# Transposed x stored by tile, a first tile in halves, and setup work moved behind the first rotation, in an eight-core two-layer encoder step

## What was changed

The host stores the transposed x tile by tile, so that one partition's part of a tile (1,024 numbers) lies in one piece; the first tile is loaded, split and used in two halves. The second projection's last four chunks are issued ahead of the first turn. On VectorE the setup of gains and masks goes from the prologue to the end of step 0, and the scaling of the rotation from the end of the step before to just ahead of its use; on ScalarE the squaring of x goes from the start of `prepare` in step c (for tile c+2) to the end of step c (for tile c+1). The weight rows of the second head are spread over steps 2 to N-1 instead of 0 to N-1. The rotation tables of tiles 1 to N-1 come in one transfer, later in the prologue, and the third x tile is loaded in the prologue.

```diff
@@ -211,6 +212,8 @@
 
             h1 = c // N + 1
             a, b = (ITEMS * s // N for s in (c % N, c % N + 1))
+            if h1 == 1 and N >= 4:
+                a, b = (ITEMS * max(s - 2, 0) // (N - 2) for s in (c % N, c % N + 1))
             return [n for n in range(ITEMS * h1 + a, ITEMS * h1 + b) if n % ITEMS < KC or h1 < HEADS]
 
         def own_before(c, parity):
@@ -244,8 +247,13 @@
 
             def load_xT(p):
                 at = rows(p)
-                wait(sp, x_lo, p - 1)
-                sp.dma_start(xraw[:, p % 2, :, :], dram["xT"][:, at].rearrange("(k p) n -> p k n", p=P)).then_inc(xT_loaded[p % 2], 16)
+                wait(sp, x_lo, p if p >= 2 else 0)
+                sp.dma_start(xraw[:, p % 2, :, :], dram["xT"][at, :].rearrange("p (k n) -> p k n", k=KC)).then_inc(xT_loaded[p % 2], 16)
+
+            def load_first_xT():
+                for half, loaded in enumerate((xT_loaded[0], x0_loaded)):
+                    sp.dma_start(xraw[:, 0, 4 * half:4 * half + 4, :], dram["xT"][rows(0), 512 * half:512 * half + 512]
+                                 .rearrange("p (k n) -> p k n", k=4)).then_inc(loaded, 16)
 
             def load_xin(p):
                 wait(sp, xsquared, p - 1)
@@ -258,8 +266,8 @@
                              .rearrange("p (b n) -> p b n", b=STREAMS)).then_inc(vc_loaded, 16)
 
             def prologue():
-                load_xT(0)
                 sp.dma_start(ga[:], dram["norm_a"]).then_inc(ga_loaded, 16)
+                load_first_xT()
                 sp.dma_start(consts["small"][:], dram["small"]).then_inc(ga_loaded, 16)
                 for n in range(4):
                     load_item(n)
@@ -269,8 +277,8 @@
                 sp.dma_start(ident, dram["ident"]).then_inc(turn_loaded, 16)
                 for n in range(4, KC):
                     load_item(n)
-                for p, t in enumerate(role.tiles[1:], 1):
-                    sp.dma_start(cs[:, p, :], dram["cs"][:, t * 96:(t + 1) * 96]).then_inc(cs_loaded, 16)
+                if N > 2:
+                    load_xT(2)
                 load_xin(1)
                 sp.dma_start(sub[:], dram["subln"]).then_inc(small_loaded, 16)
                 sp.dma_start(lam4, dram["lam"].rearrange("p (a n) -> p a n", a=2)).then_inc(small_loaded, 16)
@@ -278,6 +286,8 @@
                 sp.dma_start(masks[:, 2 * P:], dram["mask_k"][:, 0:MASK_K]).then_inc(masks_loaded, 16)
                 if role.shared:
                     sp.dma_start(block_add[:], dram["block_add"]).then_inc(masks_loaded, 16)
+                t = role.tiles[1]
+                sp.dma_start(cs[:, 1:N, :], dram["cs"][:, t * 96:(t + N - 1) * 96].rearrange("p (t n) -> p t n", n=96)).then_inc(cs_loaded, 16)
                 for n in range(KC, ITEMS):
                     load_item(n)
                 if role.sample:
@@ -285,7 +295,8 @@
 
             def step(c, proj, mid, late, tail):
                 if c + 2 < N:
-                    load_xT(c + 2)
+                    if c:
+                        load_xT(c + 2)
                     load_xin(c + 2)
                 if proj:
                     for n in items_in(c):
@@ -319,8 +330,10 @@
         def _(pe):
             def project(c, part):
                 for kc in part:
-                    if c < N and kc == 0:
-                        pe.wait_ge(x_lo, c + 1)
+                    if c == 0 and kc in (0, 4):
+                        pe.wait_ge(x_lo, 1 + kc // 4)
+                    elif c < N and kc == 0:
+                        pe.wait_ge(x_lo, c + 2)
                     if c % N == 0:
                         pe.wait_ge(w_split, ITEMS * (c // N) + kc + 1)
                     tok = (slice(None), kc, slice((c % N) * P, (c % N + 1) * P))
@@ -397,7 +410,7 @@
                     project(1, range(0, 4))
                     first = 4
                 elif c == 1:
-                    first = 4
+                    project(1, range(4, KC))
                 elif proj:
                     wait(pe, proj_free, c - 1)
                     project(c, range(0, first))
@@ -405,7 +418,7 @@
                     turn_qk(c - 1)
 
                 cut = KC - 1 if mid and tile_of(c - 1) == SAMPLE else KC
-                if proj:
+                if proj and c != 1:
                     project(c, range(first, cut))
                 if late:
                     turn_a(c - 2, 0)
@@ -413,7 +426,7 @@
                     scores(c - 1, 0)
                 if late and tile_of(c - 2) != SAMPLE:
                     turn_a(c - 2, 1)
-                if proj and cut < KC:
+                if proj and c != 1 and cut < KC:
                     project(c, range(cut, KC))
                 if mid and tile_of(c - 1) != SAMPLE:
                     scores(c - 1, 1)
@@ -446,14 +459,17 @@
                 act.wait_ge(xT_loaded[p % 2], 16 * (p // 2 + 1))
                 act.activation(xTh[:, :, p * P:(p + 1) * P], xraw[:, p % 2, :, :], ACT.Copy).then_inc(x_hi, 1)
 
+            def split_first_x(half):
+                act.wait_ge((xT_loaded[0], x0_loaded)[half], 16)
+                part = slice(4 * half, 4 * half + 4)
+                act.activation(xTh[:, part, 0:P], xraw[:, 0, part, :], ACT.Copy).then_inc(x_hi, 1)
+
             def square_x(p):
                 act.wait_ge(xin_loaded[p % 2], 16 * (p // 2 + 1))
                 act.activation(xin[:, p % 2, :], xin[:, p % 2, :], ACT.Square, accum_out=ssx[:, p:p + 1]).then_inc(xsquared, 1)
 
             def prepare(c, proj):
 
-                if c + 2 < N:
-                    square_x(c + 2)
                 if proj:
                     wait(act, proj_done, N * (c // N))
                     for n in items_in(c):
@@ -522,19 +538,24 @@
                     prepare(c, proj)
                 if mid:
                     exps(c - 1, 1)
-
-            split_x(0)
+                if c >= 1 and c + 1 < N:
+                    square_x(c + 1)
+                if c == 0:
+                    act.wait_ge(lam_step, 2)
+                    for j in range(2):
+                        act.activation(lams[:, 2 + j:3 + j], lams[:, j:j + 1], ACT.Exp).then_inc(lam_exp, 1)
+
+            split_first_x(0)
             act.wait_ge(ga_loaded, 32)
             for n in range(ITEMS):
                 split_item(n)
+                if n == 0:
+                    split_first_x(1)
                 if n == 3:
                     split_x(1)
                     square_x(0)
                 if n == KC - 1:
                     square_x(1)
-            act.wait_ge(lam_step, 2)
-            for j in range(2):
-                act.activation(lams[:, 2 + j:3 + j], lams[:, j:j + 1], ACT.Exp).then_inc(lam_exp, 1)
             run_steps(step)
 
         @block.vector
@@ -554,16 +575,21 @@
                     dve.tensor_tensor(low, raw[other, n % 4, :], f32(low), ALU.subtract).then_inc(w_split, 1)
 
             def split_x(p):
-                dve.wait_ge(x_hi, p + 1)
+                dve.wait_ge(x_hi, p + 2)
                 dve.tensor_tensor(xTl[:, :, p * P:(p + 1) * P], xraw[:, p % 2, :, :], f32(xTh[:, :, p * P:(p + 1) * P]),
                                   ALU.subtract).then_inc(x_lo, 1)
+
+            def split_first_x(half):
+                dve.wait_ge(x_hi, half + 1)
+                part = slice(4 * half, 4 * half + 4)
+                dve.tensor_tensor(xTl[:, part, 0:P], xraw[:, 0, part, :], f32(xTh[:, part, 0:P]), ALU.subtract).then_inc(x_lo, 1)
 
             def scale_rotation(p):
 
                 if p == 0:
                     dve.wait_ge(turn_loaded, 32)
                 else:
-                    dve.wait_ge(cs_loaded, 16 * (N - 1))
+                    dve.wait_ge(cs_loaded, 16)
                 dve.wait_ge(r_ready, p + 1)
                 dve.tensor_scalar(cs[:, p, :], cs[:, p, :], r[:, p:p + 1], None, ALU.mult).then_inc(cs_ready, 1)
 
@@ -581,6 +607,17 @@
                 dve.tensor_scalar(neglam[:], neglam[:], -LAM_INIT, None, ALU.add).then_inc(lam_step, 1)
                 dve.wait_ge(lam_step, 4)
                 dve.tensor_scalar(sub[:], sub[:], 0.5 * (1.0 - LAM_INIT), None, ALU.mult).then_inc(setup, 1)
+
+            def prepare_masks():
+
+                dve.wait_ge(masks_loaded, 48 if role.shared else 32)
+                own_mask = P if role.shared else 0
+                dve.tensor_copy(consts["mask_q"][:, 0:2 * P], masks[:, 0:2 * P])
+                dve.tensor_copy(consts["mask_q"][:, 2 * P:3 * P].rearrange("p (c n) -> p c n", c=role.copies),
+                                masks[:, own_mask:own_mask + role.rows].unsqueeze(1).to_broadcast([P, role.copies, role.rows]))
+                dve.tensor_copy(consts["mask_k"][:, 0:MASK_K], masks[:, 2 * P:]).then_inc(masks_ready, 1)
+                for mp, (_, other) in enumerate(halves):
+                    dve.tensor_scalar(ql[other, mp, :], ident[other, :], 0.0, None, ALU.mult)
 
             def maximum(m, mp):
                 t = tile_of(m)
@@ -632,6 +669,8 @@
                     maximum(c - 1, 0)
                 if proj:
```

(40 more changed lines are left out.)

## The computation

```python
h = rmsnorm(x, norm_a)
q, k, v, g = split(h @ w_in_a)             # per head: 128, 128, 128, 128 columns
q, k = rope(q, pos), rope(k, pos)          # two maps of 64 per head
p = masked_softmax(q @ k.T / 8)            # chunk-causal, chunks of 64 frames
a = p[:, :, 0] - lam * p[:, :, 1]          # lam from four small vectors
o = rmsnorm(a @ v, subln) * 0.8 * silu(g)
x = x + o @ w_out_a
```

## The kernel as it stood

| what | us |
|---|---|
| median of 3 runs (846.55 to 847.54) | 847.39 |
| profiled execution, its own time | 851.57 |
| its span on core 7, the slowest | 849.4 |
| spans of cores 4, 5, 6, 7 | 849.0, 847.9, 845.2, 849.4 |
| spans of cores 0, 1, 2, 3 | 679.2, 715.6, 832.2, 810.8 |
| TensorE busy on core 7, whole span | 767.5 |
| TensorE busy in 0 to 20, 20 to 40, 40 to 60, 60 to 80 | 8.00, 13.04, 19.17, 19.99 |
| VectorE busy in the same four stretches | 7.28, 11.50, 16.74, 16.70 |
| ScalarE busy in the same four stretches | 9.99, 11.15, 15.28, 16.08 |

### Its profile

How to read it: one execution, slowest core, us unless ns; L and a number is a source line. 1 busy time by engine, 2 the same in 40 slices (tenths; PEclk the granted TensorE clock), 3 DMA queues, 4 the chain that set the end, 5 groups by cost and what they waited for, 6 DMA issues and landing times. The chain is left out here.

```text
span 849.4 us, 12644 instructions; the slowest of 8 cores (679.2 to 849.4 us)
## 1 busy us (share of the span) xinstructions
PE 767.5 (90%) x4004; PEld 628.8 (74%) x4004; DVE 513.3 (60%) x1249; ACT 455.0 (54%) x1299; POOL 255.9 (30%) x530
## 2 busy tenths in 40 slices
PE   4699999999999999999999999984999996786875
PEld 3578888888888888888888888864788876664662
DVE  3588767767757767767776776762443433357413
ACT  4677656656666656665765565652332322347332
POOL 0254434434444434444434434431000001210000
PEclk9899999999999999999999999997899998799788
DMA  7751111111111111111111111102534216346300
GB/s 218 232 170 45 41 35 45 38 48 37 49 32 47 37 35 45 50 36 47 32 41 44 47 38 31 48 29 86 153 106 115 60 47 193 112 126 197 113 19 21
DMA packets 55495, 62.57 MB, mean 74 GB/s; under 512 B 7104, under 2 KB 39872, under 8 KB 55424
## 3 DMA queue, kind: packets, MB, share of 16 engines
q1 hardware_dynamic: 55424, 61.71, 24.7%
HBM read 55.63 MB, written 6.06 MB: 73 GB/s over the span
## 5 line engine op out<-in xcount | busy, mean ns | idle before, releaser
L111 PE MATMUL core_a_pj<-core_wide_h,core_a_xTh 128*128 128x512 f32 x512 | 215.3, 421 | 12.0 <-DVE core_wide_l L548 10.6
L112 PE MATMUL core_a_pj<-core_wide_l,core_a_xTh 128*128 128x512 f32 x512 | 203.8, 398 | 0.0
L113 PE MATMUL core_a_pj<-core_wide_h,core_a_xTl 128*128 128x512 f32 x512 | 203.7, 398 | 0.0
L483 ACT ACTIVATE core_a_p<-core_a_sc,core_a_nmax 128x256 f32<-128x256 f32 (+7 forms) x128 | 94.8, 742 | 73.2 <-DVE core_a_nmax L597 69.8
L111 PEld LDWEIGHTS core_a_pj<-core_wide_h,core_a_xTh 128*128 128x128 f32 x512 | 97.6, 191 | 30.5 <-issue 10.6
L113 PEld LDWEIGHTS core_a_pj<-core_wide_h,core_a_xTl 128*128 128x128 f32 x512 | 97.1, 190 | 23.8
L112 PEld LDWEIGHTS core_a_pj<-core_wide_l,core_a_xTh 128*128 128x128 f32 x512 | 97.9, 191 | 17.7
L698 POOL TENSOR_TENSOR core_a_roped<-core_a_xcos,core_a_xsin 128x128 f32<-128x128 f32 x128 | 82.9, 667 | 74.0 <-DVE core_a_xsin L644 74.0
L469 ACT ACTIVATE core_a_aT<-core_a_tr 128x512 f32<-128x512 f32 (+2 forms) x96 | 47.2, 492 | 106.9 <-PE core_a_tr L375 106.9
L597 DVE TENSOR_REDUCE core_a_nmax<-core_a_sc 128x1 f32<-128x256 f32 (+7 forms) x128 | 97.0, 758 | 4.4
L390 PE MATMUL core_a_o<-core_a_v,core_a_aT 128*128 128x128 f32 x576 | 77.4, 280 | 0.5 <-ACT core_a_aT L469 0.4
(11 more groups left out here) (190 smaller groups left out, 1381.4 us busy)
## 6 DMA issues: line engine op xcount, KB each, us to landing
core_a_raw<-in_w_in_a SPq DMA_DIRECT2D x64, 256.0 KB, 2.8
core_p_raw<-in_w_b SPq DMA_DIRECT2D x24, 192.0 KB, 3.0
core_a_xraw<-in_xT SPq DMA_DIRECT2D x8, 512.0 KB, 4.5
core_oin<-in_x SPq DMA_DIRECT2D x8, 512.0 KB, 5.4
scratch_o<-core_a_og SPq DMA_DIRECT2D x64, 64.0 KB, 1.5
core_oin<-scratch_o SPq DMA_DIRECT2D x8, 512.0 KB, 5.4
core_oa_x<-in_x SPq DMA_DIRECT2D x8, 512.0 KB, 4.1
core_w_out_b<-in_w_out_b SPq DMA_DIRECT2D x2, 2048.0 KB, 19.3
```

The source lines that it names most:

```text
L111: pe.matmul(out, stat[0], mov[0], start=first, stop=False)
L112: pe.matmul(out, stat[0], mov[1], start=False, stop=False)
L113: return pe.matmul(out, stat[1], mov[0], start=False, stop=last)
L483: act.activation(dst.rearrange("p (b n) -> p b n", b=len(ch)), sc[:, ch[0][0]:ch[0][0] + len(ch), 0:ch[0][2]], ACT.Exp, bias=nmax[:, mp:mp ...
```

## Forecast, written ahead of the run

TensorE was taken to bound the four cores with the last tile in the attention stage; gains of 7.4 us less 3.7 given back made -3.7 us, so 843.7 us, between 839.5 and 846.8.

## Timing with the edit

The kernel now needs 1.4% more time.

The changed kernel is slower: 862.03 us median of 4 runs (854.87 to 868.14) against 847.46 us (846.55 to 848.83) for the kernel before, a ratio of 1.0141 with a 95% interval of 1.0092 to 1.0189 (the 868.14 us are left out of the ratio). Repeated beside the experiments it had 1.0131 (1.0061 to 1.0202).

A forecast was written before the change was run, and what follows sets the result against it.

The forecast's parts named there:

- 5.2 us of wait for the first rotated tile: TensorE's early wait, claimed to go as VectorE's gain and mask setup moves behind the first rotation: 5.2 us gained.
- 1.5 us come back: Second projection's matmuls after that wait: about seven ran at 0.63 us instead of 0.39; some 1.5 us gained.
- the wait of the first scores: TensorE's wait for the low part of its keys, 1.7 us, estimated to grow to 2.2: 0.5 us lost.
- the start and the second tile: TensorE's start and its 1.4 us wait for the second x tile: longer runs of x may give 0.6 us each.
- steps 3 to 6 each lose 0.4 to 1 us: Attention steps where ScalarE's 1.06 us squaring now precedes the next key copies; about 3.7 us lost, including step 4's rows.
- The sign that I took for it: In step 3 of the kernel before, TensorE already idled 0.38 us for such a chain ahead of the key copies.
- two weight rows in one step: In step 4, two weight rows falling together were claimed to lose another 0.7 us.
- The outcome I gave as the strongest way to the other side: Steps 2 to 7 each stall 1.5 us from squaring and rows, start held by x transfers: about 849 us.

## Review

### Why the prediction was wrong

The forecast was 843.7 us, a gain of 3.7; the change is slower by about 7 us where cores 4 to 7 kept their clock (852.7 to 855.1 us against a median of 848.0), and by a ratio of 1.0141 with the executions in which a pair of cores had a lower one.

The main cause is the new place of the squaring of x at the end of each step on ScalarE. With the squaring alone moved to just ahead of the weight rows in the same step, everything else of the change kept, the kernel took 845.84 us (0.9987 of the kernel before, interval 0.9966 to 1.0007). The mark for the progress of TensorE is its turn of the rotated tile, one in each step: the turn of step 8 then came at 85.3 to 87.5 us, against 92.8 to 96.6 with the change at full clock and 89.0 to 91.5 before.

- Forecast: 5.2 us of wait for the first rotated tile go, and 1.5 us come back because the twelve matmuls behind it no longer run at half rate. The wait went, and the twelve ran at 0.39 to 0.40 us. Right.
- Forecast: the wait of the first scores grows from 1.7 to 2.2 us. It grew to 3.7 to 5.0 us. VectorE's gain and mask setup and two small exponentials of ScalarE, which waited 1.8 us for VectorE, came to stand just ahead of the first keys. With the setup put back alone that wait was 2.2 us, but the first turn waited 3.3 to 4.4 us; the move was worth 2.3 us net.
- Forecast: the start and the second tile give 0.6 us each. The first weights came no earlier (waits of 10.4 to 12.0 us in the two profiles of the change against 10.6 to 11.2), and the second tile's wait fell by 0.6 to 1.0 us (means of the two profiles; 0.0 to 1.5 us on cores 4 to 7, from 0.7 to 1.8). So the gain by step 2 was about 5.0 us, the mean over cores 4 to 7, not 7.4.
- Forecast: steps 3 to 6 each lose 0.4 to 1 us and step 4 another 0.7, 3.7 in all (the middles add up to 3.5). This is the step that failed. From step 2 to step 8 the loss was about 9.5 us (60.9 us on average against 51.4). I priced the squaring as 1.06 us in ScalarE's own list. I left out what its end releases: the issue of the next row-wise x tile waits for it on SyncE, and the weight row comes behind that load in the same list. So ScalarE stood 7.5 to 11 us for rows in front of its copies of the transposed probabilities, and TensorE waited for these copies. Of the 9.5 us, 6.8 are more idle time of TensorE; most of the rest are matmuls that ran at half rate behind the longer waits, which I had not counted either. With the rows issued ahead of that load alone, the waits for rows were gone, hardly any matmul ran at half rate, the six steps took 57.3 us, and the kernel was at 1.0036 (0.9999 to 1.0073). What was left is the part that I had seen, larger than priced: the keys, held up by the squaring, kept TensorE 5.7 to 7.3 us in steps 3 to 7, up to 2.5 us in one. The sign that I took for it from the kernel before, 0.38 us of idle time in step 3, is put down in its row to issue and not to a wait.
- Forecast: two weight rows in one step cost 0.7 us. With the rows spread over all eight steps again, and the squaring in its better place, the six steps took 0.6 us less on average. But the spread that starts the rows in step 2 protects the start: with one row in every step from 0 on the kernel took 853.10 us, 7.3 us more than with the squaring moved alone.
- The outcome I gave as the strongest way to the other side, squaring and rows stalling every step by 1.5 us with the start held where it was, about 849 us, named the right parts (by its own numbers 849.6). They cost about 1.6 us a step over six steps, while the start had gained only 5.0 us. I had given a slower kernel a chance of 0.07.

By step 8 the change was 4.4 us behind the kernel before, and at the last of the 64 turns of layer A still 4.5 us (572.3 against 567.8 us; means over cores 4 to 7 at full clock). So layer A loses nothing more after its first eight steps; the other 2.5 us of the 7 come behind it, and no run here says from where. Whether the stalls also bring on the lower clock that a pair of cores had in 4 of the 8 executions of the change is open. With the squaring moved alone it was in none of 12, but the change itself was not run beside these; with the squaring back at its old place for the tile two ahead, which took the stalls out of the six steps as well, it was in 7 of 10.

### What to carry to other kernels

When an operation is moved in an engine's list, price what its end releases, not its duration alone: follow its semaphore to the queue that waits on it, and then to everything that stands behind that wait in the same in-order list. A transfer whose issue waits late belongs behind the transfers that others need soon. A wait can cost more than its length: here some of the matmuls behind it ran at half rate. And where one engine sets the pace (here TensorE idled 0.7 to 3.5 us in six steps before the change), put another engine's work that is needed a step later where that engine would wait anyway, not at the end of the step that hands over.

### What the runs showed of the hardware

- The granted clock had a third level for a long stretch, between half (1.2 GHz) and full (2.4 GHz): with the change, core 6 ran 44 to 196 us at 0.80, and its 128x512 matmuls there took 0.43 us instead of 0.39, while core 5 of the same die and the same execution was at 0.99 (windows; columns: PE, PEld, DVE, ACT, POOL busy with instructions, PEclk, DMA share, GB/s; core 6 first, then core 5).

```profile
44.00:196.00 152.00, 148.14 (x692) 126.01 (x692) 101.23 (x254) 90.87 (x266) 59.00 (x120) 0.80 0.20 57
```

```profile
44.00:196.00 152.00, 142.60 (x750) 117.26 (x749) 107.88 (x278) 95.81 (x287) 64.28 (x133) 0.99 0.22 62
```

  Core 6 got 692 matmuls done in it, core 5 750. The Trainium skill (TensorE: Matmul & The Clock Gate, Seeing it yourself) states that a die goes to 13/16 of the clock, 0.81, once three of its cores run dense matmuls. The level agrees, the condition doesn't: in the kernel before, TensorE was busy 79.5 of the 80 us from 120 to 200 us on all four cores of this die, at 1.00, and here one pair of the die (core 7 had 0.81) went down without the other.
- Longer pieces of x brought no earlier start. Packets of a core over the whole kernel fell from 55,495 to 47,607 and the rate in the first 20 us went from 213 to 220 GB/s on core 7, and the first split of x, now of half a tile, began at 6.76, 5.61, 6.71 and 5.51 us on cores 4 to 7 against 6.59, 7.67, 7.24 and 6.62; yet TensorE's first matmul came no sooner, since it waits for the first weights. The Trainium skill (DMA: Bandwidth & Descriptors, Specifications) gives 512 B as the least piece for the full rate; the old pieces had that size, and the rate of the first 20 us agrees that little was left to win.
